# Down-projection operands of the MLP converted by kind after the up pairs, and one plain row fewer in the first FFN

### Which function is being tuned?

```python
def swiglu(x, w_gu, w_down):                       # d_ff = 2816
    g, u = jnp.split(x @ w_gu, 2, axis=-1)
    return (jax.nn.silu(g) * u) @ w_down

def first_block(x, ...):
    x = x + 0.5 * swiglu(rmsnorm(x, g1), ffn1_w_gu, ffn1_w_down)
    x = x + hybrid_mixer(rmsnorm(x, gm), ...)      # sigmoid(ga) * y_conv + sigmoid(gb) * y_gla
    x = x + 0.5 * swiglu(rmsnorm(x, g2), ffn2_w_gu, ffn2_w_down)
    return rmsnorm(x, gf)

def second_block(x, ...):
    ...
    h = rms_norm(x, norm_mlp)
    x = x + jnp.square(jax.nn.relu(h @ w_up)) @ w_down      # d_ff = 4096
    return rms_norm(x, norm_final)
```

### What does the change do?

In the first FFN six rows are plain, not seven. In the MLP's mixed groups the second square of a pair is written straight into TF, the combinations are built by two smaller instructions ahead of the last merge (`squares_ends`) and two behind it (`squares_middle`), and all four high and low conversions move behind the up pairs, one for each kind of combination (over all four tile pairs) and not one for each tile pair. The fourth weight sum (`total(v, 4)`, and its high part `pair_hi(v, 3)`) moves ahead of the last merge. The gates' splits and products move to other places between taps and merges. TensorE waits for each kind's low part once, where the first down pair needs it.

```diff
-JS = (7, 5)
+JS = (6, 5)
...
+    def second_of(g, j):
+        return TF[:, j // 2, 1:4:2, :] if g in MIXED else halves(TA[5])
...
+        def squares_hi(g, c):
+
+            i = (0, 3, 2, 1)[c]
+            act.wait_ge(s["tf"], 6 + 2 * g + 1 + (c % 2))
+            act.activation(THhi[:, :, i, :], TF[:, :, i, :], ACT.Copy).then_inc(s["th"], 1)
...
# ScalarE, MLP up pairs
-                pair_hi(p, 3)
-                if j > 0:
+                if j == 0:
+                    pair_hi(p, 3)
+                else:
                     second_left(p - 2)
                 tap(p, 0)
...
-                    second_square(p - 2)
+                    second_square(p - 2, g, j - 1)
...
                 own.add(act.activation(TA[7][:, RIGHT], TA[6][:, LEFT], ACT.Relu, scale=-1.0))
-                if g in MIXED and j > 0:
-                    turned_hi(1 + g, j // 2 - 1)
+                if v in PAIR:
+                    pair_hi(v, 3)
                 act.wait_ge(s["ev"], EV0[p] + 3)
...
# ScalarE, MLP down units
-                if g in MIXED and n == 0:
-                    turned_hi(1 + g, 3)
+                if g in MIXED:
+                    squares_hi(g, n)
+                if g in MIXED and n == 1:
+                    squares_hi(g, 2)
+                    squares_hi(g, 3)
...
# VectorE, MLP up pairs
-                if g in MIXED and j > 2:
-                    turned_lo(1 + g, j // 2 - 2)
...
                 if v in PAIR:
                     pair_lo(v, 1)
+                    total(v, 4)
                 else:
                     lo(v)
                 if j > 0:
-                    a_lo(60 + 8 * g, j - 1, TA[5])
+                    second_lo(g, j - 1)
                     if g in MIXED:
-                        turned_ends(j // 2 - 1)
-                        turned_middle(j // 2 - 1)
+                        squares_ends(g, j // 2 - 1)
                 merge(p, 2, TA[2][:, RIGHT])
                 if v in PAIR:
-                    total(v, 4)
                     pair_lo(v, 2)
                 else:
                     lo(v + 1)
+                if j > 0 and g in MIXED:
+                    squares_middle(g, j // 2 - 1)
...
# VectorE, MLP down units and first down pair
-                    down_pair(u, 1.0)
+                    down_pair(u, 1.0, lambda c: squares_lo(g, c))
...
+                if g in MIXED and n == 0:
+                    squares_ends(g, 3)
+                    squares_middle(g, 3)
                 feed(u + 2)
-                if g in MIXED and n == 0:
-                    turned_ends(3)
-                    turned_middle(3)
                 if g in MIXED:
-                    turned_lo(1 + g, 2 + n)
+                    squares_lo(g, n)
...
             pair_lo(p, 3)
+            if lows and p in DFIRST:
+                lows(2)
             pair_lo(p, 4)
+            if lows and p in DFIRST:
+                lows(3)
...
# FFNs, last plain row: the fourth weight sum earlier (VectorE), its high part at once (ScalarE)
                     if j == JS[f] - 1:
                         pair_lo(u + 2, 1)
+                        total(u + 2, 4)
...
                         pair_hi(u + 2, 2)
+                        pair_hi(u + 2, 3)
...
# gates: VectorE's splits and second product moved behind the second merge, ScalarE's second split behind the third tap
-            if k - 1 in SPLITS:
-                h_lo(30, SPLITS[k - 1][1], TA[7])
             if before == "w_r":
                 gated(j, p - 2)
             pair_lo(p, 4)
-            if before == "w_r":
-                gated(j + 1, p - 2)
...
             merge(p, 1, TA[1][:, RIGHT])
+            if k - 1 in SPLITS:
+                h_lo(30, SPLITS[k - 1][1], TA[7])
+            if before == "w_r":
+                gated(j + 1, p - 2)
...
# TensorE
-                    if p in DFIRST and c == 1:
+                    if p in DFIRST and c == 1 and layer(p) < 3:
                         pe.wait_ge(s["tl"], 4 * group_of(p) + kp + 1)
+                    elif p in DFIRST and c in (1, 2, 4, 6) and kp == 0 and layer(p) == 3:
+                        pe.wait_ge(s["tl"], 4 * group_of(p) + (1, 2, 4, 6).index(c) + 1)
```

More of the change, by code:

```diff
@@ L432, in chunks, with halves @@
         return ap.rearrange("p (c t) -> p c t", t=C64)
+    def halves(ap):
+        return ap.rearrange("p (h t) -> p h t", h=2)
+    def second_of(g, j):
+        return TF[:, j // 2, 1:4:2, :] if g in MIXED else halves(TA[5])
     def four(ap):
@@ L754, in ffn @@
                         tap(p, 0)
-                        pair_hi(p, 3)
+                        if g > 0:
+                            pair_hi(p, 3)
                     else:
@@ L945, in act_program, with gated_hi @@
             pair_next(v, 0)
-            for r in SPLITS.get(k, ()):
+            def gated_hi(r):
                 act.wait_ge(s["rgm"], r + 1)
                 act.activation(Hhi[:, r, :], TA[5 + r % 2 * 2], ACT.Copy).then_inc(s["ah"], 1)
+            if k in SPLITS:
+                gated_hi(SPLITS[k][0])
             tap(p, 2)
@@ L955, in act_program @@
                 hi(v + 1)
+            if k in SPLITS:
+                gated_hi(SPLITS[k][1])
             if k == 0 or name != GATES[k - 1][0]:
@@ L1137, in second_left, with second_square @@
             act.activation(TA[7][:, LEFT], BK[BANK[p][0]][:, LEFT], ACT.Relu, scale=-1.0).then_inc(s["tz"], 1)
-        def second_square(p):
+        def second_square(p, g, j):
             act.wait_ge(s["tz"], TZ[p])
             own.wait()
-            act.activation(TA[5], TA[7], ACT.Square)
+            act.activation(second_of(g, j), halves(TA[7]), ACT.Square)
         for g in range(4):
@@ L1195, in act_program @@
                 second_left(p)
-                second_square(p)
+                second_square(p, g, 7)
                 high(7, 7)
@@ L1364, in turned_middle @@
         def turned_middle(kp):
-            t1, t2, t4 = (TF[:, kp, i, :] for i in (0, 1, 3))
+            t1, t2, t4 = (TF[:, kp, i, :] for i in (0, 3, 1))
             own.wait()
@@ L1371, in turned_middle, with squares_ends, squares_middle, squares_lo @@
                                      op1=ALU.subtract).then_inc(s["tf"], 1)
+        def squares_ends(g, kp):
+            left, middle, right = TF[:, kp, 0:4:2, :], TF[:, kp, 3, :], TA[4][:, RIGHT]
+            own.add(dve.tensor_tensor(left[:, 0, :], TA[4][:, LEFT], right, ALU.subtract))
+            last = dve.tensor_tensor(left[:, 1, :], middle, right, ALU.subtract)
+            if kp == 3:
+                last.then_inc(s["tf"], 1)
+            else:
+                own.add(last)
+        def squares_middle(g, kp):
+            t1, t2, t4 = (TF[:, kp, i, :] for i in (0, 3, 1))
+            own.wait()
+            own.add(dve.scalar_tensor_tensor(out=t2, in0=t1, scalar=-1.0, in1=t2, op0=ALU.mult, op1=ALU.subtract))
+            own.wait()
+            last = dve.scalar_tensor_tensor(out=t4, in0=t2, scalar=-1.0, in1=t4, op0=ALU.mult, op1=ALU.subtract)
+            if kp == 3:
+                last.then_inc(s["tf"], 1)
+            else:
+                own.add(last)
+        def squares_lo(g, c):
+            i = (0, 3, 2, 1)[c]
+            dve.wait_ge(s["th"], 4 * (1 + g) + c + 1)
+            dve.tensor_tensor(THlo[:, :, i, :], TF[:, :, i, :], f32(THhi[:, :, i, :]),
+                              ALU.subtract).then_inc(s["tl"], 1)
         def turned_lo(i, kp):
@@ L1382, in down_last, with down_pair @@
                                      in1=X[:, n, LEFT], op0=ALU.mult, op1=ALU.add).then_inc(s["ev"], 1)
-        def down_pair(p, scale):
+        def down_pair(p, scale, lows=None):
             n, v = UNITS[p][1], p + 2
@@ L1543, in ffn @@
                     a_lo(38 * f + a, j - a, TA[6 + j % 2])
-                    if j == JS[f] - 1:
-                        total(u + 2, 4)
                 first = max(a, JS[f])
@@ L2102, in dve_program, with second_lo @@
             add_square(n, 40, 35)
+        def second_lo(g, j):
+            dve.wait_ge(s["ah"], 60 + 8 * g + j + 1)
+            dve.tensor_tensor(halves(Alo[:, j, :]), second_of(g, j), halves(f32(Ahi[:, j, :])),
+                              ALU.subtract).then_inc(s["al"], 1)
         for g in range(4):
@@ L2160, in dve_program @@
                     a_lo(60 + 8 * g, 6, TA[4])
-                    a_lo(60 + 8 * g, 7, TA[5])
+                    second_lo(g, 7)
+                if g in MIXED and n == 0:
+                    squares_ends(g, 3)
+                    squares_middle(g, 3)
                 feed(u + 2)
-                if g in MIXED and n == 0:
-                    turned_ends(3)
-                    turned_middle(3)
                 if g in MIXED:
-                    turned_lo(1 + g, 2 + n)
+                    squares_lo(g, n)
                 for step in BUILD_DN.get(n, ()) if g == 0 else ():
@@ L2310, in block @@
                     return Ahi[:, k, half], Alo[:, k, half]
-                i = (1, 2, 4, 6).index(c)
+                i = (1, 6, 4, 2).index(c)
```

### What does the profiler show before the change?

One profiled execution on the slowest core, in us unless ns is written; L12 is line 12 of the kernel. 1 busy time (PEld: TensorE's weight loads), 2 busy tenths in 40 slices (PEclk: granted clock), 3 DMA queues, 4 the chain that ended last, 5 costly groups with the idle time before them and its releaser, 6 DMA issues. The chain is left out here.

```text
span 1760.3 us, 27645 instructions
## 1 busy us (share of the span) xinstructions
PE 1742.2 (99%) x10839; PEld 1551.8 (88%) x10839; DVE 1246.8 (71%) x1903; ACT 880.7 (50%) x1418; POOL 236.2 (13%) x310
## 2 busy tenths in 40 slices
PE   9999999999999999999999999999999999999998
PEld 7889999778888899988898999988877888898997
DVE  7847987666777546755883798774687686787874
ACT  6425646453433335733552564654556442656574
POOL 1002221000001012200110222200231010222210
PEclk9999999999999999999999999999999999999999
DMA  7246766422135356633544676644411353656552
GB/s 224 78 138 171 189 166 155 132 81 82 61 96 144 96 138 171 160 111 98 144 115 138 167 194 161 154 137 127 112 57 59 96 144 94 155 153 165 153 144 72
DMA packets 92560, 230.18 MB, mean 131 GB/s; under 512 B 11760, under 2 KB 13040, under 8 KB 92432
## 3 DMA queue, kind: packets, MB, share of 16 engines
q1 hardware_dynamic: 60240, 153.78, 28.7%
q0 software_dynamic: 30912, 72.56, 19.0%
q10 hardware_dynamic: 1280, 2.08, 0.3%
HBM read 224.17 MB, written 2.10 MB: 129 GB/s over the span
## 5 line engine op out<-in xcount | busy, mean ns | idle before, releaser
L2344 PE MATMUL ps<-BThi,wh 128*128 128x256 f32 x1232 | 344.2, 279 | 8.9 <-ACT tm L648 8.8
L2346 PE MATMUL ps<-BThi,wl 128*128 128x256 f32 x1232 | 343.8, 279 | 0.0
L2345 PE MATMUL ps<-BTlo,wh 128*128 128x256 f32 x1232 | 343.6, 279 | 0.0
L2244 PE MATMUL ps<-Ahi,wh 128*128 128x512 f32 x721 | 282.8, 392 | 1.7 <-DVE Alo L1478 1.7
L2245 PE MATMUL ps<-Alo,wh 128*128 128x512 f32 x721 | 280.7, 389 | 0.0
L2246 PE MATMUL ps<-Ahi,wl 128*128 128x512 f32 x721 | 280.7, 389 | 0.0
L1269 DVE TENSOR_TENSOR wl<-raw,wh 128x1024 fp32r<-128x1024 f32 (+1 forms) x182 | 221.0, 1216 | 40.7 <-ACT wh L620 39.0
L2344 PEld LDWEIGHTS ps<-BThi,wh 128*128 128x128 f32 x1232 | 234.9, 191 | 10.1 <-issue 9.7
L2345 PEld LDWEIGHTS ps<-BTlo,wh 128*128 128x128 f32 x1232 | 234.3, 190 | 0.0
L2346 PEld LDWEIGHTS ps<-BThi,wl 128*128 128x128 f32 x1232 | 234.2, 190 | 0.0
L620 ACT ACTIVATE wh<-raw 128x1024 fp32r<-128x1024 f32 (+1 forms) x182 | 186.0, 1031 | 46.5 <-PE ps L2246 31.5
(11 more groups left out here) (398 smaller groups left out, 3295.5 us busy)
## 6 DMA issues: line engine op xcount, KB each, us to landing
SUM<-in_w_gu POOLq DMA_DIRECT2D x128, 256.0 KB, 4.5
raw<-in_w_gu SPq DMA_DIRECT2D x96, 256.0 KB, 3.5
SUM<-in_w_up POOLq DMA_DIRECT2D x48, 256.0 KB, 4.7
raw<-in_w_gu SPq DMA_DIRECT2D x22, 512.0 KB, 3.7
raw<-in_w_d SPq DMA_DIRECT2D x20, 512.0 KB, 4.0
raw<-in_w_dn SPq DMA_DIRECT2D x20, 512.0 KB, 3.9
raw<-in_w_up SPq DMA_DIRECT2D x36, 256.0 KB, 3.6
SUM<-in_w_d POOLq DMA_DIRECT2D x24, 256.0 KB, 4.3
```

The source lines that it names most:

```text
L2244: pe.matmul(ps, wh[:, c], hi[:, k, :], start=(k == 0), stop=False)
L2344: pe.matmul(ps, whi[:, w], bhi, start=(new and kp == 0), stop=False, skip_group_check=not new)
L2345: pe.matmul(ps, whi[:, w], blo, start=False, stop=False, skip_group_check=not new)
L2346: last = pe.matmul(ps, wlo[:, w], bhi, start=False, stop=(kp == 3), skip_group_check=not new)
```

### How fast was the old version?

| | |
|---|---|
| median of 3 runs | 1761.4 us (1760.29 to 1762.59) |
| the profiled execution's own time | 1762.07 us |
| span of the profile | 1760.3 us, mean granted clock 0.996 |
| TensorE (PE) busy | 1742.2 us, 99% |
| VectorE (DVE) busy | 1246.8 us, 71% |
| ScalarE (ACT) busy | 880.7 us, 50% |
| GpSimd (POOL) busy | 236.2 us, 13% |

### What happened to the run time?

Run time went down by 0.73%.

The changed kernel takes 1748.8 us (median of 4 runs, 1747.86 to 1749.15) against 1761.6 us before (1760.29 to 1762.59): ratio 0.9927, 95% interval 0.9910 to 0.9944. That is 12.9 us less, where 10.5 us less was forecast; the time lies at the low end of the stated range, just outside it. The profiled execution took 1747.86 us, its span is 1745.7 us and its mean granted clock 1.000, where the profile before had 0.996.

A forecast was written before the change was run, and what follows sets the result against it. The prediction took TensorE, busy 99% of the span, to bound the kernel. From 1761.4 us it took 1.4 (row), 7.7 (first-tap waits) and 1.4 (late activations), giving 1750.9 us, range 1748.8 to 1754.0.

The forecast's parts named there:

- which wait ends, and why: MLP mixed groups: with conversions moved from ScalarE's queue, the tap comes some 1.9 us earlier, leaving a few tenths per wait.
- the price of a wait: MLP mixed groups: of four waits for an up pair's first tap, 8.6 us in all, 7.7 us was counted as saved.
- what stays of the waits: MLP: a few tenths of each first-tap wait stay; conversions moved into two down units and the first down pair find room.
- a late low part: MLP mixed groups: two waits for a late activation's low part, 0.9 us, fall with their like in the next group; 1.4 us.
- the strongest counter-case: Before both groups' first down pair: eight conversions run one behind another, some 9 us per group, about 1768 us; slower 0.03.
- the plain row: First FFN: one row turned from plain to pair saves about 1.4 us, if activation blocks due one row earlier come in time.
- The gates: The gates' moved work was claimed to be worth some tenths of a us either way, with no term in the sum.

### Why was the prediction right about the mechanism and wrong on the size?

**The main cause.** In the MLP's second and third group of feature tiles, TensorE had stood still four times for about 2.2 us, waiting for ScalarE to copy a partial result out of PSUM. The change took two pieces of work out of ScalarE's queue between VectorE's last merge and that copy, the conversion of a combination and that of the weight sum, and the waits shrank to 0.2 to 0.4 us. That is 7.5 us of waits in all in the MLP, and about 6.2 us more because TensorE's clock no longer falls behind them. With the MLP's part of the change alone the kernel took 1748.6 us, as with all of it (1748.8 us), against 1760.2 us for the kernel before beside it.

**Right: which wait ends, and why.** The forecast followed ScalarE's order (idle for a combination, convert it, two activations, a weight sum, then the copy) and said that the wait would shrink to a few tenths. After, the copy starts at 1512.56 us into the span, 1.5 us behind the end of the merge, and TensorE waits 0.39 us. Before, it started 3.1 us behind the merge's end (1512.07 to 1515.13):

```profile
1512.73 0.62 ACT L1190 ACTIVATE tm<-tm 128x512 f32<-128x512 f32 x1
...
1514.86 0.36 ACT L1137 ACTIVATE tm<-ps 128x256 f32<-128x256 f32 x1
```

The conversion held the first of the two activations until 1512.73, 0.7 us behind the merge, and the weight sum, from 1513.92 until 1514.86, took another 0.9 us: the two moves together are the 1.6 us, the weight sum's the larger. No run has one without the other. That VectorE's merge would stay where it was held as well (1510.63 against 1511.65 us before, where TensorE comes to its wait 0.77 us earlier too: 1512.69 against 1513.46).

**Wrong: the price of a wait.** The forecast counted each removed wait at its own length, 7.7 us for the four, and put the clock at nothing. It left out that behind such a wait TensorE ran at the lower of its clocks: the granted clock over the 3.72 us behind each of these waits was 0.54 to 0.64, the 256-column matmuls started 0.21 us apart and not 0.11 us, and each such stretch cost 1.5 to 1.6 us more, about 6.2 us for four. The sign was on the page: the mean granted clock was 0.996, and 0.4% of 1760 us is 7 us. The Trainium skill, "TensorE: Matmul & The Clock Gate", section "HAM oscillation — how this bites in real kernels", describes this pattern in a kernel that waits about 3 to 5 us for a DMA between bursts of matmuls: the next burst starts at half rate, and that is paid on each wait. The trace agrees on the pattern, 19 matmuls in a window that holds 32 at the full rate; the waits here were shorter, 2.0 to 2.2 us, and it came all the same. With a copy on ScalarE added three times at the four places, the waits came back at 2.2 us, the lower clock came back behind three of the four in the profiled execution, and the kernel took 1761.9 us; with one copy the waits were 0.7 to 0.9 us, the clock stayed, and it took 1751.2 us.

**Wrong: what stays of the waits.** The forecast took 9.1 us from the MLP's waits (7.7 for the copies, 1.4 for a late low part); 7.5 us went (10.3 to 2.8 us). Both old kinds did what was forecast. What it missed is that the low conversions put into the first down pair make VectorE's merges late: two new waits of 0.5 us there and two of 0.3 us in the pair behind. On ScalarE the conversions found room, so the strongest counter-case, all of them run one behind another in front of the down pairs for 1768 us, did not happen.

**Wrong: the plain row.** One row turned from plain to pair was to give 1.4 us "if the activation blocks still come in time". Its matmuls gave 1.25 us (10.88 to 9.63 us), but the condition failed: VectorE, which builds those blocks, runs late into the first pair, and the stretch from the first pair to the first down matmul takes 20.66 us (72.43 to 93.09) where two undisturbed pairs would take 19.26 us. So 1.40 us was lost again. The timeline after shows ScalarE held for the fourth weight sum and the copy behind it late:

```profile
74.69 1.06 ACT L637 ACTIVATE wh<-SUM 128x1024 fp32r<-128x1024 f32 x1 [2.50 <-issue]
...
76.17 0.36 ACT L654 ACTIVATE tm<-ps 128x256 f32<-128x256 f32 x1
...
76.68 0.36 PE L2404 MATMUL ps<-BThi,wh 128*128 128x256 f32 x1 [0.97 <-ACT tm L654]
```

VectorE's sum runs from 73.92 us for 0.68 us and ends as ScalarE goes on. With the first FFN's seven plain rows made six and nothing else changed, the kernel took 1762.05 us against 1760.2 us before: the row is no gain in either order.

**The gates** lost a little: TensorE's waits for a copy between 700 and 800 us went from 0.8 to 1.7 us. They were not run by themselves, and the forecast had put them at some tenths either way.

**The sum again**, from the traces: 7.5 us of waits in the MLP, 6.2 us of clock, -0.15 us for the row (1.25 less 1.40), -0.9 us for the gates: 12.7 us. The medians lie 12.9 us apart, the two profiled spans 14.6 us. Of the rest between the spans 0.6 us lie in the first two units and 1.4 us between 906 and 941 us: a wait of 0.2 us in the profile before, and behind it matmuls of 256 columns that start 0.118 us apart there and 0.113 us apart in the one after. The cause of that is open, and with the MLP's part of the change alone 0.8 us went there too. That the forecast came within 2.4 us is partly luck: the clock, left out on one side, and the row, the gates and the new waits, missed on the other, partly cancelled.

**Left open:** which of the four waits are followed by a fall in a single run of the kernel before. Its 19 runs beside the experiments lie between 1757.0 and 1762.7 us, wider than the 1.3 us of the changed kernel's, and the mean granted clock of each is on record: nine at 0.995 or 0.996 have a median of 1761.6 us, four at 0.997 one of 1760.2 us, six at 0.998 or 0.999 one of 1759.0 us. The 1.6 us of one fall are 0.001 of 1760 us, so the faster runs fit fewer falls, and what the change gains depends on how many there are; where they come only a trace shows.

### What carries over to other kernels?

Price a stall of TensorE with what comes behind it: look at the granted clock in a window right after the wait, and at the distance of the matmuls' starts, since the busy time hides it. A mean clock of 0.996 on the page was worth nearly as much here as the waits themselves. And a row moved from a slow form to a fast one pays only if the engine that feeds the fast form has time to spare at that place; read that engine's lateness at the first use, not its mean busy share.

### What did the runs show of the hardware?

Between the MLP's pairs, waits of up to 0.9 us left TensorE's clock at 2.4 GHz. Of twelve waits of 1.98 to 2.19 us (four each in the kernel before, in the one with six plain rows alone and in the one with three added copies) eleven were followed by 1.2 GHz, with a granted clock of 0.54 to 0.67 over the next 3.72 us, and one of 2.17 us, in the same execution as three that were, was not. So the fall is not sure, and where it comes it costs 1.4 to 1.6 us. The Trainium skill, "TensorE: Matmul & The Clock Gate", section "What's actually happening", says of the rise of the clock at the start of a kernel that its moment varies, as it depends on where the first matmul lands in a window of the chip's own that runs free. It does not say so of a fall, and no run here shows that window; why the one wait was not followed by a fall stays open.
